# Attention probabilities: scaled by 1/sum inside the product that turns them

## The chip, the cores and the metric

The kernel runs on one core of one Trainium2 chip, a single launch for the whole step. The metric is the device time of one execution in microseconds (us). Before the change, the median of three runs is 1474.03 us.

## What is computed

Two layers of a streaming encoder for 512 prompt frames (one stream) and 8 running streams of 16 new frames each. Every layer has a projection, an attention over keys that an indexer selects, a gated unit, an output projection and a mixture of experts. The change touches the attention alone. Cut to what matters there:

```python
def dsa_attend(q, qi, wi, limit, keys, vals, kidx, topk):
    ...
    _, sel = lax.top_k(score, topk)
    ...
    logits = jnp.einsum('bqhgd,bqkhd->bqhgk', q, k_sel) * (HEAD_DIM ** -0.5)
    logits = jnp.where(valid[:, :, None, None, :], logits, -jnp.inf)
    p = jax.nn.softmax(logits, axis=-1)
    o = jnp.einsum('bqhgk,bqkhd->bqhgd', p, v_sel)
```

The kernel does not gather the selected keys. It adds a mask of large negative numbers to the logits over all keys, so that the softmax gives the others zero.

## The kernel before, in words

All data is float32. The order of the work is written out by hand: each engine has one list of instructions, and semaphores tie the lists together.

**The attention stage.** In each layer it has 40 units: for each of four prompt tiles of 128 queries (tiles 0 to 3, with 128, 256, 384 and 512 keys) 8 heads, and for the 8 streams together (called tile 4, 272 key columns) 8 units. Two units make a pair, so there are 20 pairs: 0 to 3 are tile 0, 4 to 7 tile 1, 8 to 11 tile 2, 12 to 15 tile 3, 16 to 19 the streams. `ATT_UNITS` and `TILE_OF` hold this. Unit n uses the probability buffer `probs[n % 4]` in SBUF.

What happens to pair p, by engine and line:

- PE makes the logits in PSUM (`logits`, lines 913, 915 and 916), two pairs ahead, once DVE has the logits of pair p - 2 out (`p_raw`).
- DVE adds the mask, writes the sums to `probs`, and takes each row's maximum (`masked_logits`, line 1650; line 1658 then scales the two negated maxima, a 128 x 2 tile, and signals `p_raw`). Its buffer must be free: it waits for the turning product of the unit four before (`pt_psum`).
- ScalarE takes the exponential in place and sums it (`exps`, line 1283).
- DVE takes the reciprocals of the two sums (`roots`, line 1663). For the streams it also writes a copy of the 16 own-frame columns, multiplied by the reciprocal and masked by stream, as a third block of 128 columns (line 1668).
- ScalarE multiplies the probabilities by the reciprocals, in place (`normalise`, line 1289), and signals `p_ready` for each unit.
- PE turns each block of 128 x 128 probabilities by a transpose with the identity (`probs_transposes`, line 929): 1, 2, 3, 4 blocks for a unit of tiles 0 to 3, and 3 for a unit of the streams.
- ScalarE moves the turned blocks out of PSUM to SBUF (`probs_out`, line 1299), and PE multiplies them with the values (`values`, lines 942, 953, 964), one pair behind.

PE's list for each p is: logits of p + 2, turning of p, a part of a dense projection (`fill`, line 776, pairs 0 to 14, three or two k-steps in turn: after two, p = 2, 5, 8, 11, 14, a projection is complete), values of p - 1. ScalarE's list for each p is: the completed fill moved out (`proj_out`, line 1219, where the pair before completed one), a finished tile's output moved out (`tile_out`, line 1303, where a tile ended), the turned blocks of p - 1 (line 1299), the scaling of p (line 1289), the exponentials of p + 1 (line 1283). DVE's list is: reciprocals of p, masked logits of p + 1, some rounds of key selection for later tiles (`select`, line 1441), and for p below 10 a step of the layer norm's statistics (`ln_step`, lines 1634 and 1636).

**POOL.** The last step of the layer norm's statistics, at p = 9, lets POOL start: two small instructions, then five 128 x 512 instructions at line 636, then ten multiplications and additions of 128 x 512 at line 640.

**The streams' start.** The logits of pair 16 (line 915) wait for `stream_scores`, which DVE gives when it has done the last round of key selection at p = 13, after line 1658 of pair 14.

After the stage PE goes on with the gate projections (line 743), which start as soon as the last `values` has been issued.

The tile `more` holds the streams' queries in its columns 0 to 512 and 2048 to 2560 during the stage; a weight is loaded into it only when the stage has ended.

Of the kernel before, what the change touches and what calls it, by code (L numbers as in the profile page):

```python
# [17 lines left out]
ALU = mybir.AluOpType  # L18
ACT = mybir.ActivationFunctionType
AX = mybir.AxisListType  # L20

P = 128
DEPTH, D = 2, 1024
SEQ, STREAMS, FRAMES, PAST = 512, 8, 16, 256
# [21 lines left out]
KEYS = [P * (t + 1) for t in range(PT)] + [PAST + FRAMES]  # L46
# [56 lines left out]
def filled(i, L, e):  # L103
# [9 lines left out]
    p_ready=40, pt_psum=40, pt_done=40, pv_done=20, stream_scores=1, o_psum=5, o_done=5, ks_psum=8, ks_done=6, qts_done=2,  # L113
# [11 lines left out]
def prior(name, L):  # L125

    return L * PER_LAYER[name]
# [3 lines left out]
PBUF = 4  # L131
# [4 lines left out]
ATT_UNITS = PROMPT_UNITS + STREAM_UNITS  # L136
# [10 lines left out]
def over(ap, n, axis, shape):  # L147

    return ap.unsqueeze(axis).broadcast_to(shape)


def build(nc, a, o):
    ctx = ExitStack()
    with ctx:
# [56 lines left out]
        qts = [more[:, 2048 * g:2048 * g + 512].rearrange("p (s r) -> p s r", s=4) for g in range(KV)]  # L211


        ki_rep = kt[:, :]
        qis_rep = more[:, 2048:3072].rearrange("p (h c d) -> p h c d", h=IH, c=4)
        kis_rep = more[:, 3072:3200]
# [493 lines left out]
        def _(pe):  # L710
# [22 lines left out]
            for L in range(DEPTH):  # L733
# [185 lines left out]
                def probs_transposes(p):  # L919
                    if p == 0:  # L920
                        pe.wait_ge(qts_done, prior("qts_done", L) + 2)
                    for n in (2 * p, 2 * p + 1):
                        t, j, g = ATT_UNITS[n]
                        pe.wait_ge(p_ready, prior("p_ready", L) + n + 1)
                        if n >= 2:
                            pe.wait_ge(pt_done, prior("pt_done", L) + n - 1)
                        blocks = range(t + 1) if t < PT else (0, 1, 3)
                        for i, c in enumerate(blocks):
                            mm = pe.transpose(banks[2 + n % 2][:, i * P:(i + 1) * P],  # L929
                                              probs[n % PBUF][:, c * P:(c + 1) * P], idm)  # L930
                        mm.then_inc(pt_psum, 1)

                def values(p):
# [256 lines left out]
        def _(act):  # L1190
# [9 lines left out]
            for L in range(DEPTH):  # L1200
# [83 lines left out]
                                   bias=nmx[:, k:k + 1], scale=ATT_SCALE, accum_out=den[:, k:k + 1]).then_inc(p_exp, 1)  # L1284

                def normalise(n):
                    t, k = ATT_UNITS[n][0], n % PBUF
                    act.wait_ge(rden_ready, prior("rden_ready", L) + n // 2 + 1)
                    act.activation(probs[k][:, 0:KEYS[t]], probs[k][:, 0:KEYS[t]], ACT.Copy,  # L1289
                                   scale=rden[:, k:k + 1]).then_inc(p_ready, 1)  # L1290

                def probs_out(n):
                    t = ATT_UNITS[n][0]
# [99 lines left out]
        def _(dve):  # L1393
# [3 lines left out]
            def then(ins):  # L1397

                count[0] += 1
                ins.then_inc(dve_chain, 1)  # L1400
                dve.wait_ge(dve_chain, count[0])
# [171 lines left out]
            for L in range(DEPTH):  # L1573
# [86 lines left out]
                def roots(p):  # L1660
                    t, k = TILE_OF[p], 2 * p % PBUF
                    dve.wait_ge(p_exp, prior("p_exp", L) + 2 * p + 2)
                    ins = V.reciprocal(rden[:, k:k + 2], den[:, k:k + 2])
                    if t == PT:

                        then(ins)
                        for h in range(2):
                            ins = V.scalar_tensor_tensor(probs[k + h][:, 3 * P:4 * P].rearrange("p (b i) -> p b i", b=STREAMS),
                                                         over(probs[k + h][:, PAST:PAST + FRAMES], STREAMS, 1, [P, STREAMS, FRAMES]),
                                                         rden[:, k + h:k + h + 1],  # L1670
                                                         own_of[:, ATT_UNITS[2 * p + h][1], :].unsqueeze(2).broadcast_to([P, STREAMS, FRAMES]),
                                                         ALU.mult, ALU.mult)
                    ins.then_inc(rden_ready, 1)

                turn_rows(PT)
# [176 lines left out]
```

## Time and profile before

| | |
|---|---|
| three runs | 1470.98, 1478.52, 1474.03 us; median 1474.03 |
| profiled execution | 1474.07 us, of which the span from first to last instruction is 1472.3 us |
| busy in the span | PE 89%, PE weight loads 49%, DVE 36%, ScalarE (ACT) 23%, POOL 15% |
| chain that ended last | PE 78%, DVE 5%, DMA 5%, issue 4%, ACT 4% |
| mean granted clock of PE | 0.952 of full speed |

The profile shows one execution. The span is cut to the program's instructions. PE is the matmul engine; PEld are its weight loads, which overlap. A matmul record's end is modelled, so the time from one record's start to the next tells more than a record's length. Idle time before an instruction is put down to what released it. The attention stage is the stretch from 158 to 256 us in layer 0, and from 873 to 972 us in layer 1.

### The profile page before, as it was taken

The numbers are of one execution on the slowest core, as the hardware profiler recorded it, in microseconds if no ns is written. First come the engines' busy times: TensorE is split into PE (matmuls) and PEld (weight loads), VectorE is DVE, ScalarE is ACT, GpSimd is POOL, SyncE is SP. The second block draws the span as 40 slices with busy tenths as digits, with TensorE's granted clock in tenths as the row PEclk, the third lists the DMA queues.
The fourth block names the chain that finished last, engine by engine and source line by source line (L and its number), as shares of the span: only waits on it lengthen the run. The fifth ranks groups of instructions, "written<-read, shape, count | busy, mean of one in ns | idle before, by whom it ended". The sixth has DMA issues, their size and how long they took to land.

```text
span 1472.3 us, 15258 instructions
## 1 busy us (share of the span) xinstructions
PE 1313.5 (89%) x5660; PEld 727.1 (49%) x5660; DVE 535.8 (36%) x1502; ACT 341.9 (23%) x773; POOL 222.1 (15%) x304
## 2 busy tenths in 40 slices
PE   7999898999999995988599999899999999879780
PEld 5654345544444454555475544564444445445550
DVE  1278885110111136222335779631101113442115
ACT  2232466100001100222214236541000020112121
POOL 5011033000000001223231200600000000022313
PEclk9999999999999996999799999999999999979895
DMA  8302102503304315899662210051060060369966
GB/s 236 114 13 59 58 1 70 171 1 103 111 0 167 119 51 204 342 405 374 232 150 66 63 57 1 22 180 40 0 214 1 27 244 29 140 244 409 401 230 236
DMA packets 95483, 205.61 MB, mean 140 GB/s; under 512 B 26464, under 2 KB 35904, under 8 KB 95408
## 3 DMA queue, kind: packets, MB, share of 16 engines
q1 hardware_dynamic: 80800, 178.13, 34.2%
q0 software_dynamic: 14608, 26.49, 5.1%
q8 instruction: 46, 0.75, 0.2%
q14 instruction: 29, 0.24, 0.0%
HBM read 196.29 MB, written 27.78 MB: 152 GB/s over the span
## 4 chain that ended last, share of the span: by engine, by line
PE 78%; DVE 5%; DMA 5%; issue 4%; ACT 4%; PEld 1%; PEldq 1%; POOL 1%; SPq 0%; POOLq 0%; ACTq 0%; DVEq 0%
PE bank L743 34%; PE bank L1025 9%; PE bank L1060 9%; PE bank L1106 6%; DMA uv<-xd,mb 3%; PE bank L1117 3%; PE bank L776 3%; PE bank L1093 2%; PE bank L825 1%; DVE stat L1658 1%; PE bank L1042 1%; PE bank L729 1%; PE bank L929 1%; PE bank L829 1%; PE bank L1101 1%
## 5 line engine op out<-in xcount | busy, mean ns | idle before, releaser
L743 PE MATMUL bank<-ring,xt 128*128 128x512 f32 (+1 forms) x1120 | 433.4, 544 | 8.3 <-DMA ring<-in_w_in 5.5
L743 PEld LDWEIGHTS bank<-ring,xt 128*128 128x128 f32 x1120 | 214.2, 194 | 209.5 <-issue 189.2
L1727 DVE TENSOR_TENSOR scr<-scr,bank 128x512 f32<-128x512 f32 x20 | 13.7, 687 | 368.6 <-PE bank L1025 368.6
L1060 PE MATMUL bank<-ring,xt 128*128 128x512 f32 x320 | 141.0, 595 | 0.0
L539 POOL TENSOR_SCALAR stat<-stat 128x1 f32<-128x1 f32 (+1 forms) x27 | 11.3, 418 | 802.8 <-ACT uv L1193 614.3
L1337 ACT ACTIVATE scr<-bank,stat 128x512 f32<-128x512 f32 x40 | 25.3, 683 | 347.9 <-PE bank L743 347.9
L1060 PEld LDWEIGHTS bank<-ring,xt 128*128 128x128 f32 x320 | 59.5, 191 | 67.8 <-issue 67.8
L776 PE MATMUL bank<-ring,xt 128*128 128x512 f32 x160 | 75.4, 605 | 0.0
L1025 PE MATMUL bank<-ring,att 128*128 128x512 f32 x160 | 72.5, 596 | 2.2 <-ACT sgt L1329 1.8
L1025 PE MATMUL bank<-ring,sgt 128*128 128x512 f32 x160 | 71.9, 593 | 0.0
L743 PE MATMUL bank<-more,xt 128*128 128x512 f32 x160 | 70.3, 593 | 0.0
L1762 DVE TENSOR_TENSOR xt<-bank,gain 128x512 f32<-128x512 f32 x68 | 43.8, 686 | 65.8 <-PE bank L1093 65.7
L1106 PE MATMUL bank<-ring,xt 128*64 128x256 f32 x480 | 66.1, 382 | 0.3 <-issue 0.3
L1441 DVE MAX8 stat<-mb 128x8 f32<-128x256 f32 (+3 forms) x114 | 61.6, 540 | 3.0
L1769 DVE SCALAR_TENSOR_TENSOR xt<-bank,uv,xt 128x128 f32<-128x128 f32 x34 | 11.9, 351 | 134.9 <-ACT xt L1358 134.9
L1441 DVE MATCH_REPLACE8 mb<-stat,mb 128x256 f32<-128x256 f32 (+3 forms) x114 | 59.7, 524 | 0.0
L674 POOL DMA_INDIRECT yd<-scr,mb x34 | 34.1, 1002 | 168.4 <-ACT scr L1367 162.7
L1093 PE MATMUL bank<-ident,uv 128*128 128x128 f32 x272 | 41.6, 300 | 18.9 <-DMA uv<-xd,mb 18.9
L1093 PEld LDWEIGHTS bank<-ident,uv 128*128 128x128 f32 x272 | 35.0, 196 | 43.5 <-issue 32.3
L1025 PEld LDWEIGHTS bank<-ring,att 128*128 128x128 f32 x160 | 30.0, 190 | 41.3 <-issue 39.1
L929 PE MATMUL bank<-ident,scr 128*128 128x128 f32 x208 | 35.1, 293 | 16.4 <-ACT scr L1289 16.4
L743 PEld LDWEIGHTS bank<-more,xt 128*128 128x128 f32 x160 | 30.4, 190 | 38.2 <-issue 38.2
(285 smaller groups left out, 1810.0 us busy)
## 6 DMA issues: line engine op xcount, KB each, us to landing
ring<-in_w_in SPq DMA_DIRECT2D x12, 2048.0 KB, 9.2
ring<-in_w_ed SPq DMA_DIRECT2D x32, 512.0 KB, 18.1
ring<-in_w_eg SPq DMA_DIRECT2D x26, 512.0 KB, 10.0
ring<-in_w_eu SPq DMA_DIRECT2D x26, 512.0 KB, 17.1
ring<-in_w_out SPq DMA_DIRECT2D x4, 2048.0 KB, 12.4
more<-in_w_ed SPq DMA_DIRECT2D x14, 512.0 KB, 11.2
qkv<-in_w_eg SPq DMA_DIRECT2D x12, 512.0 KB, 6.7
qkv<-in_w_eu SPq DMA_DIRECT2D x12, 512.0 KB, 8.1
```

The lines of the kernel that those rows point to most:

```text
L674: pool.indirect_dma_start(out=yd, in_=yout[z], in_offset=None, out_offset=bass.IndirectOffsetOnAxis(ap=index(b, 1, q), axis=0), bounds_che ...
L743: mm = pe.matmul(out, xt[:, k, t * P:(t + 1) * P], rhs[:, k, :], start=(k == 0), stop=(k == KD - 1))
L776: mm = pe.matmul(banks[7][:, :], xt[:, k, t * P:(t + 1) * P], rhs[:, k, :], start=(k == 0), stop=(k == KD - 1))
L929: mm = pe.transpose(banks[2 + n % 2][:, i * P:(i + 1) * P], probs[n % PBUF][:, c * P:(c + 1) * P], idm)
L1025: mm = pe.matmul(b[2 + half_][:, :], src[:, j, t * P:(t + 1) * P], w[:, 4 * half_ + j, :], start=(j == 0), stop=(j == 3))
L1060: mm = pe.matmul(banks[5 + n % 3][:, :], xt[:, k, t * P:(t + 1) * P], w[:, k, :], start=(k == 0), stop=(k == KD - 1))
L1093: mm = pe.transpose(banks[first + k // 4][:, (k % 4) * P:(k % 4 + 1) * P], xin[q][:, k:D:KD], idm)
L1106: mm = pe.matmul(banks[2 + z][BR * h:BR * h + BR, 0:2 * P].rearrange("p (m f) -> p m f", m=2), xin_t[z][:, k, BR * h:BR * h + BR], w[:, :, ...
L1117: mm = pe.matmul(banks[4 + c][BR * h:BR * h + BR, :], hidden_t[z][:, BR * h:BR * h + BR], two[h][1][c] if two[h] is places[PLACES - 1] els ...
L1337: ins = act.activation(scr[:, c0:c0 + 512], banks[4 * (n % 2) + m][:, :], ACT.Sigmoid, scale=rs1[:, n % NT:n % NT + 1])
L1441: make(*args, **kwargs).then_inc(dve_chain, 1)
L1762: V.tensor_tensor(xin_t[z][:, 4 * hf:4 * hf + 4, :], banks[first + hf][:, :].rearrange("p (k r) -> p k r", k=4), gain[:, L, 1, 4 * hf:4 * ...
```

## The change

The pass of ScalarE over the probabilities goes. In its place ScalarE scales the identity by the reciprocals of a unit's sums, one per row, into one of four 128 x 128 tiles `shares`, in `more`. PE multiplies each block of unscaled probabilities with that diagonal tile in an ordinary matmul, where it was a transpose with the identity: the result is the turned block with each query's column scaled. ScalarE waits, before it writes a `shares` tile again, for the turning product of the unit four before. For the streams, DVE's copy of the own-frame columns is no longer multiplied by the reciprocal, and so does not wait for it. No instruction changes its place in any engine's list.

```diff
+        shares = [more[:, 1024 + P * i:1024 + P * (i + 1)] for i in range(PBUF)]
...
                         for i, c in enumerate(blocks):
-                            mm = pe.transpose(banks[2 + n % 2][:, i * P:(i + 1) * P],
-                                              probs[n % PBUF][:, c * P:(c + 1) * P], idm)
+                            mm = pe.matmul(banks[2 + n % 2][:, i * P:(i + 1) * P], probs[n % PBUF][:, c * P:(c + 1) * P],
+                                           shares[n % PBUF], start=True, stop=True)
                         mm.then_inc(pt_psum, 1)
...
                 def normalise(n):
-                    t, k = ATT_UNITS[n][0], n % PBUF
+                    k = n % PBUF
                     act.wait_ge(rden_ready, prior("rden_ready", L) + n // 2 + 1)
-                    act.activation(probs[k][:, 0:KEYS[t]], probs[k][:, 0:KEYS[t]], ACT.Copy,
-                                   scale=rden[:, k:k + 1]).then_inc(p_ready, 1)
+                    if n >= PBUF:
+                        act.wait_ge(pt_psum, prior("pt_psum", L) + n - PBUF + 1)
+                    act.activation(shares[k], ident[:, :], ACT.Copy, scale=rden[:, k:k + 1]).then_inc(p_ready, 1)
...
                     if t == PT:
-
-                        then(ins)
                         for h in range(2):
-                            ins = V.scalar_tensor_tensor(probs[k + h][:, 3 * P:4 * P].rearrange("p (b i) -> p b i", b=STREAMS),
-                                                         over(probs[k + h][:, PAST:PAST + FRAMES], STREAMS, 1, [P, STREAMS, FRAMES]),
-                                                         rden[:, k + h:k + h + 1],
-                                                         own_of[:, ATT_UNITS[2 * p + h][1], :].unsqueeze(2).broadcast_to([P, STREAMS, FRAMES]),
-                                                         ALU.mult, ALU.mult)
+                            ins = V.tensor_tensor(probs[k + h][:, 3 * P:4 * P].rearrange("p (b i) -> p b i", b=STREAMS),
+                                                  over(probs[k + h][:, PAST:PAST + FRAMES], STREAMS, 1, [P, STREAMS, FRAMES]),
+                                                  own_of[:, ATT_UNITS[2 * p + h][1], :].unsqueeze(2).broadcast_to([P, STREAMS, FRAMES]),
+                                                  ALU.mult)
```

## Rows read from the trace of the kernel before

**Rows 1.** The page, busy time: us, share of the span, instructions.

```profile
PE 1313.5 (89%) x5660; PEld 727.1 (49%) x5660; DVE 535.8 (36%) x1502; ACT 341.9 (23%) x773; POOL 222.1 (15%) x304
```

**Rows 2.** Table by stretches, layer 0: us, busy PE, PEld, DVE, ACT, POOL, clock, DMA.

```profile
170.00:180.00 10.00, 8.79 (x36) 3.76 (x35) 9.28 (x28) 5.21 (x18) 0.00 (x0) 1.00 0.01 2
```

**Rows 3.** View of line 929, whole span: durations ns min/median/max; idle before it (us, times).

```profile
L929 PE MATMUL bank<-ident,scr x208: 272/273/477, 161.6 to 970.3; 128*128 128x128 f32 x104
...
  ACT scr L1289: 42.7, 56
```

**Rows 4.** Timeline of PE after the stage: start us, us, instruction, xcount.

```profile
263.51 4.63 PE L987 MATMUL bank<-uv,ring 128*128 128x128 f32 x40
...
275.21 2.35 PE L994 MATMUL bank<-ident,uv 128*128 128x128 f32 x20
```

**Rows 5.** View of line 1289, ScalarE's pass.

```profile
L1289 ACT ACTIVATE scr<-scr,stat x80: 385/521/732, 161.0 to 969.5; 128x128 f32<-128x128 f32 x16, 128x256 f32<-128x256 f32 x16, 128x384 f32<-128x384 f32 x16, 128x512 f32<-128x512 f32 x16
```

**Rows 6.** Timeline of PE, layer 1: turning of pairs 4, 5, 6, 9, 11, 12, 13.

```profile
892.99 0.65 PE L929 MATMUL bank<-ident,scr 128*128 128x128 f32 x4
...
898.28 0.83 PE L929 MATMUL bank<-ident,scr 128*128 128x128 f32 x4 [0.87 <-ACT scr L1289]
...
902.55 0.83 PE L929 MATMUL bank<-ident,scr 128*128 128x128 f32 x4 [0.29 <-ACT scr L1289]
...
917.11 1.05 PE L929 MATMUL bank<-ident,scr 128*128 128x128 f32 x6 [0.97 <-ACT scr L1289]
...
927.78 0.87 PE L929 MATMUL bank<-ident,scr 128*128 128x128 f32 x6
...
932.52 1.27 PE L929 MATMUL bank<-ident,scr 128*128 128x128 f32 x8 [0.28 <-ACT scr L1289]
...
939.50 1.27 PE L929 MATMUL bank<-ident,scr 128*128 128x128 f32 x8 [1.08 <-ACT scr L1289]
```

**Rows 7.** Timelines of DVE and POOL, layer 1: line 1658 of pairs 13, 14; line 640.

```profile
929.82 0.17 DVE L1658 TENSOR_SCALAR stat<-stat 128x2 f32<-128x2 f32 x1
...
935.98 9.30 DVE L1658 TENSOR_SCALAR stat<-stat 128x2 f32<-128x2 f32 x1
...
932.95 12.31 POOL L640 TENSOR_TENSOR uv<-uv,ring 128x512 f32<-128x512 f32 x10
```

**Rows 8.** Timelines, layer 0: PE pairs 4, 11, 14, 15, 16's logits; DVE; POOL.

```profile
177.97 0.84 PE L929 MATMUL bank<-ident,scr 128*128 128x128 f32 x4 [0.42 <-ACT scr L1289]
...
212.96 0.87 PE L929 MATMUL bank<-ident,scr 128*128 128x128 f32 x6
...
232.55 0.70 PE L915 MATMUL bank<-qkv,more 128*128 128x272 f32 x2 [3.01 <-DVEq L1708]
...
234.46 1.04 PE L929 MATMUL bank<-ident,scr 128*128 128x128 f32 x8
...
240.28 1.04 PE L929 MATMUL bank<-ident,scr 128*128 128x128 f32 x8
...
215.00 0.33 DVE L1658 TENSOR_SCALAR stat<-stat 128x2 f32<-128x2 f32 x1
...
221.16 9.83 DVE L1658 TENSOR_SCALAR stat<-stat 128x2 f32<-128x2 f32 x1
...
218.66 12.31 POOL L640 TENSOR_TENSOR uv<-uv,ring 128x512 f32<-128x512 f32 x10
```

**Rows 9.** Layer 1: PE's pair 16 logits, pair 15 turning; table by stretches (clock 0.91).

```profile
946.83 0.70 PE L915 MATMUL bank<-qkv,more 128*128 128x272 f32 x2 [2.47 <-DVEq L1708]
...
956.24 1.04 PE L929 MATMUL bank<-ident,scr 128*128 128x128 f32 x8
...
940.00:950.00 10.00, 7.53 (x40) 4.84 (x39) 8.09 (x12) 4.74 (x12) 5.92 (x6) 0.91 0.07 28
```

**Rows 10.** Timeline of PE, layer 0: turning of pairs 18 and 19.

```profile
250.78 0.96 PE L929 MATMUL bank<-ident,scr 128*128 128x128 f32 x6 [1.02 <-ACT scr L1289]
...
253.71 0.96 PE L929 MATMUL bank<-ident,scr 128*128 128x128 f32 x6 [1.13 <-ACT scr L1289]
```

## The prediction

> **What bounds the kernel now.** I read the page first. PE is busy for 89% of the span [rows 1], so the question is whether the attention stage, about 98 us in each layer (158 to 256 us and 873 to 972 us), also runs at PE's pace. The table by stretches says that early in the stage it does not quite: between 170 and 180 us DVE is busy for 9.28 of 10 us and PE for 8.79 [rows 2]. The view of one line then shows how the turned product meets ScalarE's pass: line 929 has 208 matmul records, one for each 128 x 128 block of probabilities in two layers, and PE stood idle before it for 42.7 us in 56 places until ScalarE's pass at line 1289 had ended [rows 3]. That is what the change can hope for. The timeline shows what this idle time is. Some of it is absorbed slack, because DVE paces the copy. Some of it hangs on a chain that PE itself starts: its fill ends, ScalarE moves that fill out, moves the turned blocks out, scales, and only then does PE go on. Such a wait moves with PE and hides nothing.
>
> The last thing to see is the largest wait of the stage. In layer 0 POOL runs ten adjacent multiplications and additions (line 640) from 218.66 to 230.97 us. DVE's tiny instruction at line 1658, which makes the negated maxima of pair 14, starts at 221.16 and takes 9.83 us, until POOL is through; the one before it, at 215.00, took 0.33 [rows 8]. Layer 1 is the same: 9.30 us, ending at 945.28 when POOL ends at 945.26 [rows 7]. I call this being **caught**. Behind it PE waits 3.01 us in layer 0 and 2.47 us in layer 1 for pair 16's logits [rows 8, 9]. Which of DVE's line-1658 instructions is caught depends on a race between PE's pace and POOL's start, and the change alters PE's pace.
>
> **The change part by part.**
>
> *ScalarE's pass* becomes a 128 x 128 copy in every tile. The pass takes 385 ns at 128 columns, 521 in the middle and 732 at 512 [rows 5], so the first copy of a pair is ready earlier by nothing in tile 0, 0.13 us in tile 1 (0.51 to 0.385), some 0.24 in tile 2 (between the two), 0.34 in tile 3 and 0.14 for the streams. ScalarE is no bound; the gain counts only where PE waits for it, and there the second unit's copy, which now holds PE up for some 0.18 us inside the pair (0.83 against 0.65 us for four blocks, [rows 6]), stops mattering too. The added wait of ScalarE for the turned product four units back costs nothing: ScalarE has by then already moved that very product out. The new tile lies in a buffer that is loaded only after the stage.
>
> *PE's product.* A transpose is one record: 20 of them took 2.35 us, so with a last record of 0.273 us they follow each other every 0.109 us. An ordinary 128 x 128 float32 product is two records, since line 987 has 40 for its 20 products in a layer, and they took 4.63 us, one each 0.112 us [rows 4]. So a block costs 0.223 us in place of 0.109: **0.114 us more**. With 2, 4, 6, 8 and 6 blocks in a pair of tiles 0, 1, 2, 3 and the streams, a pair gains 0.23, 0.46, 0.69, 0.92 and 0.69 us of PE time; 104 blocks make 11.9 us in a layer.
>
> *DVE's masked copy* for the streams loses its wait on the reciprocal and one operand, at most some 0.1 us in each of four pairs a layer. I count it with the stream credit below.
>
> **Layer 1 up to the race.** Tile 0 is DVE's; I carry 0.13 us out of it. Pair 4 starts at 892.99 without a wait: shift 0.13 + 0.46 = 0.6. Pairs 5 and 6 wait 0.87 and 0.29 us for ScalarE chains that PE starts, so the shift goes through and each adds 0.46 - 0.13 - 0.18 = 0.15: 0.9. Pair 7 adds 0.46, pair 8 adds 0.69, pair 9 (a wait of 0.97, the same kind) 0.69 - 0.24 - 0.18 = 0.27, pair 10 adds 0.69: **3.0 us** [rows 6]. Pair 11's product then begins at 930.8 instead of 927.78. DVE's masked pass of pair 13 needs that product out of its buffers. Before, its line 1658 began 2.04 us after the product (929.82, [rows 7]). Now the first unit is ready 0.34 later, and the second arrives 0.67 after the first instead of inside DVE's 0.61 us, another 0.06: 2.44 us. So line 1658 of pair 13 would start at 933.25, while POOL's line 640 starts at 932.95 [rows 7]. POOL's start does not move: it follows DVE's selection, which needs no PE result that is late by then. **Pair 13 is caught, by about 0.3 us.**
>
> **Layer 0.** There pair 4 did wait, 0.42 us, for a copy that DVE paced [rows 8], and takes up the first 0.45 us. The shift at pair 11 is 2.55, line 1658 starts at 212.96 + 2.55 + 2.44 = 217.95, and POOL at 218.66 [rows 8]: **not caught, by 0.7 us.**
>
> **The sum.** Layer 0: from pair 11 to the end of pair 13 the shift grows to 2.55 + 0.69 + 2 x (0.92 - 0.34 - 0.19) = 4.0 us; the idle 3.01 us in front of pair 16's logits take that much back, leaving 1.0. Pairs 14 to 19 add 2 x 0.92 + 4 x 0.69 = 4.6; the waits at pairs 18 and 19, 1.02 and 1.13 us [rows 10], and some 0.3 of shorter copies come off. Layer 0 ends **3.2 us** later.
>
> Layer 1, caught: line 1658 of pair 13 ends at 945.28. Before, in layer 0, the release at 230.99 was followed 3.47 us later by its pair's product (234.46); so pair 13's product starts at 948.75. From one pair's product to the next, PE needs 6.8 us (939.50 to 946.83 less 2.47 idle, with the 1.91 us of stream logits, 232.55 to 234.46) and 5.82 us (234.46 to 240.28) [rows 6, 8, 9], now 0.7 and 1.0 more: pair 15 starts at 963.1 against 956.24 [rows 9], 6.85 late. The rest, as in layer 0, is 0.92 + 4 x 0.69 - 2.15 - 0.3 = 1.2. That makes 8.1. In layer 1 the granted clock fell to 0.91 after the 2.47 us of idleness, and 946.83 to 956.24 took 9.41 us against 7.73 in layer 0 [rows 8, 9]; PE now stands idle longer there, so if the dip comes back another 1 to 1.7 us are lost: 8.1 to 9.8, of which I take **8.7**, since layer 0's 3.01 us of idleness saw no dip. The two layers run one after the other and PE is the chain on both sides, so their shifts add: 3.2 + 8.7 = 11.9 us. The profiled execution took 1474.07 us (span 1472.3), practically the median of 1474.03. Forecast: **1486.0 us**. Half a per cent, 7.4 us, is about what a measurement of this kernel can tell from no change.
>
> **A rule against the rows.** The rows show DVE held for 9.83 and 9.30 us, through the rest of ten instructions of 1.23 us each on POOL (12.31 us in all, [rows 7]). The Trainium skill (SBUF — State Buffer, Who interferes with whom) says that of a DVE instruction in a two-port mode and a POOL instruction, whoever issues first holds the shared port pair for the whole instruction and the other blocks; read so, DVE would get in after one POOL instruction, 1.23 us at most. By that rule the catch in layer 1 would cost about 1 us and the sum would be near rival A's. The trace disagrees twice over, so I go by it.
>
> **The rivals.**
>
> *A. Neither layer is caught.* The margin in layer 1 is 0.3 us, and the 34 blocks of pairs 4 to 10, at 10 ns of error each, are 0.34. Then layer 1's shift of 4.5 us meets 2.47 of idleness and ends, by the same steps, at 2.0 + 4.6 - 2.45 = 4.2, or 2.5 if the dip goes with the idle time. Total 5.7 to 7.4: about **1480.6**. For it: POOL starts 0.7 us later in layer 0. Against: all extra product time lies ahead of the race.
>
> *B. Both are caught.* Layer 0's release at 230.99 leads by the same steps to pair 15 at 248.8 against 240.28, 8.5 late, and 9.7 at the end: 9.7 + 8.7 = 18.4, **1492.5**. For it: first products after a wait may start more slowly. Against: 0.7 us of margin.
>
> *C. Not slower: the product costs what the transpose did.* If a block stayed one record, the copies' credit would be all that counts; up to pair 13 POOL's end swallows it, and the streams keep some 0.5 us a layer: **1473**. It decides if a block takes under about 0.13 us. Against: every ordinary float32 product of the trace has two records.
>
> **How the numbers follow.** Forecast 0.52, A 0.28, B 0.12, C 0.05, something else 0.03. A lies below 7.4 us a little more often than not, and C is no change: same 0.30; the forecast, B and the rest of A: slower 0.66; faster 0.04. The range takes in A's lower part and B: 1477.5 to 1493.5.
>
> **What would show it.** Line 929's successor with 416 records instead of 208; ScalarE's pass near 385 ns throughout; in layer 1 a line-1658 instruction of some 11 to 12 us that begins right after POOL's line 640, one pair earlier than before, and PE idle 4 us and more behind it; in layer 0 the long one still on pair 14, and PE hardly idle before pair 16's logits. I am wrong if the products do not double, if POOL's start moves along with PE, or if the long DVE instruction sits on the same pair in both layers.

## The result, and the profile after

| | median | runs |
|---|---|---|
| before | 1475.77 us | 1470.98 to 1478.52, 4 runs |
| changed | 1492.6 us | 1483.93, 1492.01, 1493.18, 1493.62 |

Changed over before: 1.011, 95% interval 1.0079 to 1.0142. That is slower by more than the noise, inside the range, 6.6 us above the forecast and at rival B's 1492.5. The profiled execution took 1493.18 us (span 1491.4).

The busy times on the page answer to [rows 1], the chain's line below them to the table that stands with the kernel before.

```profile
PE 1339.1 (90%) x5868; PEld 750.6 (50%) x5868; DVE 538.9 (36%) x1502; ACT 330.3 (22%) x773; POOL 221.2 (15%) x304
...
PE 83%; DVE 5%; DMA 4%; issue 3%; ACT 3%; PEldq 1%; POOL 0%; PEld 0%; SPq 0%; POOLq 0%; ACTq 0%; DVEq 0%
```

PE has 208 records more, and 25.6 us more work. Lines have moved by up to three: 929 is now 930, 1289 is 1292, 1658 is 1660, 640 is 641. The views of the product and of ScalarE's copy answer to [rows 3, 5]. The first line is from the view of line 929 before: DVE's masked pass waited for the product for 1.4 us, in 3 places.

```profile
  DVE scr L1650: 1.4, 3
```

```profile
L930 PE MATMUL bank<-more,scr x416: 272/275/583, 162.1 to 994.0; 128*128 128x128 f32 x139
...
  ACT more L1292: 27.3, 28
...
  DVE scr L1652: 26.4, 20
  ACT ring L1301: 18.3, 22
```

```profile
L1292 ACT ACTIVATE more<-ident,stat x80: 384/401/416, 161.5 to 992.5; 128x128 f32<-128x128 f32 x80
```

The records doubled, and the copy is at its one-block price. PE's wait for ScalarE fell from 42.7 to 27.3 us, as was hoped. The lines "who waited" show the product late: DVE's masked pass (line 1652, before it was 1650) stood idle for 26.4 us until a product had ended, where it had been 1.4.

The stage is read from its first logits to the first gate projection behind it. Before, the two stages took 98.42 us (158.14 to 256.56) and 99.73 us (872.80 to 972.52); now 110.73 us (158.62 to 269.35) and 111.24 us (885.00 to 996.23). That is 12.3 and 11.5 more, 23.8 in all. The spans differ by 19.1 only, since the rest of the span came out at 1269.5 against 1274.2 us. In the executions profiled here, of all kernels that compute the same, that rest lies anywhere between 1268.3 and 1275.7 us, and the changed kernel alone has 1269.5 in one execution and 1272.5 in another (after_again), so a part of any difference of a few us between two single profiles is no effect of an edit. The stages compare far better than the spans.

The timelines of layer 0 in the changed kernel answer to [rows 8]: PE (pair 11's product and fill; logits and product from 231 us on), DVE, POOL.

```profile
217.47 1.60 PE L930 MATMUL bank<-more,scr 128*128 128x128 f32 x12
...
231.51 1.13 PE L914 MATMUL bank<-kt,sgt 64*128 64x512 f32 x4 [3.45 <-DVE stat L1660]
...
234.80 3.78 PE L930 MATMUL bank<-more,scr 128*128 128x128 f32 x16 [2.16 <-ACT more L1292]
...
213.98 0.17 DVE L1660 TENSOR_SCALAR stat<-stat 128x2 f32<-128x2 f32 x1
...
219.96 11.50 DVE L1660 TENSOR_SCALAR stat<-stat 128x2 f32<-128x2 f32 x1
...
208.86 10.32 POOL L637 TENSOR_SCALAR uv<-uv,stat 128x512 f32<-128x512 f32 x5
219.16 12.27 POOL L641 TENSOR_TENSOR uv<-uv,ring 128x512 f32<-128x512 f32 x10
```

The row at 219.96 is the one to find. It is pair 13's instruction now, not pair 14's: it began 0.8 us after POOL's ten, was held for 11.50 us, and pair 15's logits (231.51) waited for it. Layer 1 answers to [rows 7].

```profile
946.58 11.52 DVE L1660 TENSOR_SCALAR stat<-stat 128x2 f32<-128x2 f32 x1
...
945.78 12.29 POOL L641 TENSOR_TENSOR uv<-uv,ring 128x512 f32<-128x512 f32 x10
...
961.45 3.78 PE L930 MATMUL bank<-more,scr 128*128 128x128 f32 x16 [1.22 <-ACT more L1292]
```

Again 0.8 us late. Both layers are caught. The table by stretches (columns as in [rows 2], the clock third from the end) shows PE's clock around it.

```profile
158.00:168.00 10.00, 7.51 (x32) 4.28 (x32) 7.05 (x30) 6.70 (x22) 0.00 (x0) 0.83 0.66 210
...
228.00:238.00 10.00, 4.39 (x21) 3.50 (x20) 8.78 (x21) 5.56 (x14) 4.09 (x4) 0.76 0.07 26
```

PE is busy for 4.39 of 10 us beside the catch, and the granted clock falls; the 16-record product behind it takes 3.78 us. The same product before the catch, at 222.63, took 2.05. The first row, at the start of the stage, matters too (below).

### The profile page after: what moved, and what is told of

Its sections match the earlier page's. It is cut to its first block, busy times and chain, and to the rows that moved or that the text cites. A ratio compares the mean times of both kernels' runs of the same rounds, so it can differ in the third digit from the quotient of the medians.

```text
span 1491.4 us, 15746 instructions
## 1 busy us (share of the span) xinstructions
PE 1339.1 (90%) x5868; PEld 750.6 (50%) x5868; DVE 538.9 (36%) x1502; ACT 330.3 (22%) x773; POOL 221.2 (15%) x304
## 4 chain that ended last, share of the span: by engine, by line
PE 83%; DVE 5%; DMA 4%; issue 3%; ACT 3%; PEldq 1%; POOL 0%; PEld 0%; SPq 0%; POOLq 0%; ACTq 0%; DVEq 0%
PE bank L744 33%; PE bank L1026 9%; PE bank L1061 9%; PE bank L1107 7%; PE bank L1118 4%; PE bank L930 3%; PE bank L777 3%; DMA uv<-xd,mb 2%; PE bank L1094 2%; DVE stat L1660 2%; PE bank L826 1%; PE bank L1043 1%; PE bank L730 1%; PE bank L943 1%; DVE x L1785 1%
## 5 line engine op out<-in xcount | busy, mean ns | idle before, releaser
L930 PE MATMUL bank<-more,scr 128*128 128x128 f32 x416 | 60.6, 297 | 11.1 <-ACT more L1292 10.9
L930 PEld LDWEIGHTS bank<-more,scr 128*128 128x128 f32 x416 | 54.1, 204 | 27.4 <-ACT more L1292 16.3
L1768 DVE SCALAR_TENSOR_TENSOR xt<-bank,uv,xt 128x128 f32<-128x128 f32 x34 | 11.9, 351 | 134.1 <-ACT xt L1360 134.1
L1107 PEld LDWEIGHTS bank<-ring,xt 128*64 128x64 f32 x480 | 41.1, 140 | 22.9 <-issue 6.9
```

The source lines that it names most:

```text
L930: mm = pe.matmul(banks[2 + n % 2][:, i * P:(i + 1) * P], probs[n % PBUF][:, c * P:(c + 1) * P], shares[n % PBUF], start=True, stop=True)
L1107: mm = pe.matmul(banks[2 + z][BR * h:BR * h + BR, 0:2 * P].rearrange("p (m f) -> p m f", m=2), xin_t[z][:, k, BR * h:BR * h + BR], w[:, :, ...
```

## The experiments

The theory: two records for a block make PE late, so that pair 13's scaled maxima lose a race against POOL's line 640, and the hold is most of the loss. (The last clause will not stand.) The first rival: the products alone cost it, since 104 blocks by 0.114 us make 11.9 us a layer, which is also what the stages lost. A second: ScalarE's copies and their waits do. All stages in one table (us; "held" is the small DVE instruction held, by pair, layer 0 / layer 1):

| kernel | layer 0 | layer 1 | held | time over before |
|---|---|---|---|---|
| before | 98.42 | 99.73 | pair 14: 9.83 / 9.30 | |
| changed | 110.73 | 111.24 | pair 13: 11.50 / 11.52 | 1.011 [1.0079, 1.0142] |
| after_again | 111.29 | 110.83 | pair 13: 11.52 / 11.51 | 1.0121 [1.0098, 1.0143] |
| after_min | 103.73 | 102.27 | selection: 4.80 / 5.88 | 1.0018 [0.9998, 1.0038] |
| after_late | 103.42 | 103.73 | none | 1.002 [1.0001, 1.0038] |
| after_late0 | 103.41 | 111.28 | none / pair 13: 11.51 | 1.0069 [1.0045, 1.0093] |
| after_gap | 103.72 | 103.49 | none | 1.0025 [1.0011, 1.0039] |
| after_turned | 99.17 | 99.49 | pair 14: 10.85 / 10.70 | not comparable |
| before_caught | 106.81 | 107.42 | pair 13: 10.91 / 10.91 | 1.0087 [1.0058, 1.0117] |
| before_product | 110.95 | 111.84 | pair 13: 12.07 / 11.30 | 1.0175 [1.016, 1.0189] |
| before_wait | 101.22 | 99.76 | pair 14: 9.85 / 9.35 | 1.0005 [0.999, 1.0019] |
| before_late | 95.37 | 95.02 | none | 0.9951 [0.9936, 0.9966] |
| before_self | 95.39 | 95.04 | none | 0.9956 [0.994, 0.9972] |
| before_gap | 95.39 | 95.56 | none | 0.9948 [0.9932, 0.9965] |

### The small instruction taken away (after_min)

The masked pass of the changed kernel writes negated, scaled logits, so that its minimum is the bias at once and nothing is left to scale.

```diff
...
-   scale=1.0, scalar=NEG, op0=ALU.add, op1=ALU.max, accum_out=mx[:, k + h:k + h + 1])
+   scale=-ATT_SCALE, scalar=-NEG, op0=ALU.add, op1=ALU.min, accum_out=nmx[:, k + h:k + h + 1])
...
-   V.tensor_scalar(nmx[:, k:k + 2], mx[:, k:k + 2], -ATT_SCALE, None, ALU.mult).then_inc(p_raw, 1)
+   V.nop().then_inc(p_raw, 1)
...
-   bias=nmx[:, k:k + 1], scale=ATT_SCALE, accum_out ...
+   bias=nmx[:, k:k + 1], scale=-1.0, accum_out ...
```

> The changed kernel without the instruction that the race is about: DVE's masked pass now leaves the negated, scaled logits and takes their minimum, which is the exponential's bias, so the 128 x 2 scaling of the maxima goes. Theory (the loss is mainly a lost race: POOL's ten additions and multiplications hold that small instruction of pair 13 for 11.5 us, in both layers): nothing is held before the streams' selection, the loss falls to the products' own price less what is hidden, about 3 us a layer: 1479 to 1483 us. Rival (the 104 products a layer at 0.114 us more, 11.9 us a layer, are the whole loss and the race is beside the point): 1489 to 1494 us.

Measured: 1477.04 us, ratio 1.0018, below the theory's band and far below the rival's. The stages are 7.0 and 9.0 us shorter than in the changed kernel with every product and copy still in them, so the products are not the whole loss: so much hangs on that one 128 x 2 instruction. The stages are still 5.3 and 2.5 us longer than before. Something else was held in its place, the last step of the key selection, in layer 0 from 224.87 until POOL's end at 229.51:

```profile
224.87 4.80 DVE L1443 TENSOR_SCALAR mb<-mb 128x272 f32<-128x272 f32 x1
...
217.17 12.34 POOL L641 TENSOR_TENSOR uv<-uv,ring 128x512 f32<-128x512 f32 x10
```

### POOL made to wait for pair 13 (after_late)

```diff
+                            if step == 1 and t == 0:
+                                pool.wait_ge(p_raw, prior("p_raw", L) + 14)
                             pool.wait_ge(ln_done, prior("ln_done", L) + NT * (step - 1) + t + 1)
```

> The changed kernel, with POOL made to wait before its ten multiplications and additions until DVE has given pair 13's maxima, some 1 us. Nothing else differs. Theory: the race is won in both layers again, pair 14 is held as before the change, PE waits little: 1479 to 1484 us. Rival (products alone): no change, 1489 to 1494 us.

Measured: 1476.68 us, ratio 1.002. The timelines of DVE and POOL in layer 0:

```profile
219.41 0.17 DVE L1662 TENSOR_SCALAR stat<-stat 128x2 f32<-128x2 f32 x1
...
225.21 0.68 DVE L1662 TENSOR_SCALAR stat<-stat 128x2 f32<-128x2 f32 x1
...
226.94 0.32 DVE L1445 TENSOR_SCALAR mb<-mb 128x272 f32<-128x272 f32 x1
...
219.66 12.41 POOL L643 TENSOR_TENSOR uv<-uv,ring 128x512 f32<-128x512 f32 x10 [0.97 <-DVE stat L1662]
```

The race is won and the time is back at 1.002 of before, though the stages are still 5.0 and 4.0 us longer than before; POOL's ten begin only 1.0 us later in the stage (61.54 us after its start; in the changed kernel 60.54). But pair 14's instruction, which the theory had held as before, began in the middle of POOL's ten and was through after 0.68 us, and the time came out below the theory's band. No theory so far says why it was not held. That became the question of the runs below.

### The catch without the products (before_caught)

```diff
                     then(ins)
+                    if p == 13:
+                        dve.wait_ge(ln_done, prior("ln_done", L) + NT + 1)
                     V.tensor_scalar(nmx[:, k:k + 2], mx[:, k:k + 2], -ATT_SCALE, None, ALU.mult).then_inc(p_raw, 1)
```

> The kernel before, with transposes, but the race lost on purpose: DVE waits before the scaling of pair 13's maxima until POOL has done the first of the ten. Theory: it is then held until POOL's last, 11 us, and pairs 13 to 15 come 6.8 us later in each layer, 9 with the clock's fall: 1488 to 1494 us. By the rule that a held instruction gets in after the one POOL instruction that runs, it is held some 1.2 us and the time is that of before, within 3 us: 1475 to 1479. Rival (products alone): at most some 3 us a layer: 1475 to 1482.

Measured: 1488.52 us, ratio 1.0087; the stages are 8.4 and 7.7 us longer than before with not one product changed. PE's timeline in layer 0:

```profile
231.12 2.08 PE L913 MATMUL bank<-kt,sgt 64*128 64x512 f32 x4 [8.63 <-DVE stat L1660]
234.73 1.97 PE L929 MATMUL bank<-ident,scr 128*128 128x128 f32 x8 [1.53 <-ACT scr L1289]
236.49 3.61 PE L776 MATMUL bank<-ring,xt 128*128 128x512 f32 x6
```

PE's wait is 8.63 us, and the three steps behind it take 2.08, 1.97 and 3.61 us where the timelines elsewhere have 1.13, 1.27 and 2.74. In this execution idleness was paid twice. The held instruction came in behind the first of the ten and waited for the tenth, so the rule of one POOL instruction falls here, and so does the rival.

### The two halves of the change (after_turned, before_product)

after_turned keeps the copies, waits and shorter DVE work and takes the transpose back:

```diff
-   mm = pe.matmul(banks[2 + n % 2][:, i * P:(i + 1) * P], probs[n % PBUF][:, c * P:(c + 1) * P],
-                  shares[n % PBUF], start=True, stop=True)
+   mm = pe.transpose(banks[2 + n % 2][:, i * P:(i + 1) * P],
+                     probs[n % PBUF][:, c * P:(c + 1) * P], idm)
```

> The changed kernel with the transposes put back: ScalarE still makes the diagonal of reciprocals, and waits as in the change, but PE turns with the identity. It leaves out the scaling by the reciprocals. Theory: without the products' price the race is won as before, and the shorter copies give at most 1 us a layer: 1472 to 1477. Rival (ScalarE's new copy, its wait or its new tile cost the time): 1485 us or more.

Measured: 1695.41 us. Its unscaled rows change what the experts get (the rest of its span is 1495.6 us), so its stages alone compare: 99.17 and 99.49 us, within 0.8 of before, and pair 14 held as before.

before_product does the reverse: the kernel before, ScalarE's pass kept, with the product by the identity.

```diff
-   mm = pe.transpose(banks[2 + n % 2][:, i * P:(i + 1) * P],
-                     probs[n % PBUF][:, c * P:(c + 1) * P], idm)
+   mm = pe.matmul(banks[2 + n % 2][:, i * P:(i + 1) * P], probs[n % PBUF][:, c * P:(c + 1) * P],
+                  idm, start=True, stop=True)
```

> The kernel before with one edit: the turned blocks by an ordinary product with the identity, ScalarE's pass over the probabilities kept. My theory (two records for a block make PE late for the race; the copies on ScalarE have no part in it): both layers caught on pair 13, line 1658 of 11 to 12 us, stages of 110 to 113 us, time 1490 to 1498 us. Rival (half or more of the loss comes from ScalarE's new copies and their waits): stages under 105 us and 1478 to 1484 us.

Measured: 1498.57 us, ratio 1.0175, a little above the expected band; stages of 110.95 and 111.84, both caught. So the products make the race lost, and the second rival falls. All that ScalarE's shorter pass gives back is 0.2 and 0.6 us of stage, the first between two stages whose clock differed at their start (1.00 here, 0.83 in the change). The times lie further apart than the stages (1498.57 here, 1492.6 for the change); two of nine executions of the changed kernel were some 7 us shorter than the others, none of these five was. How much of the gap that explains is open.

### The catch that the kernel before already had (before_wait, before_late)

The edit of after_late in the kernel before: in before_wait with the same 14, pair 13's maxima, which are ready long before POOL begins; in before_late with 15, pair 14's.

```diff
+                            if step == 1 and t == 0:
+                                pool.wait_ge(p_raw, prior("p_raw", L) + 15)
```

> The kernel before, with one wait added ahead of POOL's line 640: for pair 13's negated maxima, which had been ready at 215.33 us when POOL began at 218.66, so nothing should move. My theory (whichever comes first, a small DVE instruction that begins within POOL's ten is held to their end): pair 14's instruction of line 1658 takes 9.8 and 9.3 us again, the stages 98 and 100 us, the time is within 0.5% of before. Rival (the run after_late let such an instruction in after 0.68 us because a wait stands in POOL's train, not because of its timing): it takes under 1.3 us here too, PE's 3.01 and 2.47 us of idleness go, and the time falls by 4 to 7 us.

> The kernel before, POOL's line 640 waiting for pair 14's negated maxima, one pair later than in before_wait, so that POOL begins at about 221.4 us and pair 14's instruction is not held. My theory (the hold is what PE's 3.01 and 2.47 us of idleness cost, with the clock's dip in layer 1): the stages take 95 to 97 us, the time is 1466 to 1471 us, faster than both kernels. Set against the changed kernel with nothing held (103.42 and 103.73 us in after_late), it gives the products' price without a catch: 7 to 8 us a layer. Rival (that idleness is slack that something else would have filled): stages of 98 to 100 us and no change in time.

Measured: before_wait 1473.42 us, ratio 1.0005; before_late 1464.16 us, ratio 0.9951. In before_wait nothing moved, and pair 14 was held for 9.85 and 9.35 us: a wait that stands in the program, already met, does nothing.

```profile
222.04 9.85 DVE L1660 TENSOR_SCALAR stat<-stat 128x2 f32<-128x2 f32 x1
...
209.25 10.33 POOL L636 TENSOR_SCALAR uv<-uv,stat 128x512 f32<-128x512 f32 x5
219.55 12.31 POOL L642 TENSOR_TENSOR uv<-uv,ring 128x512 f32<-128x512 f32 x10
```

Its layer 0 shows by accident what the clock costs. PE idled for 3.01 us as in [rows 8], but this time the clock fell to 0.72 in 228:238, where the kernel before had 1.00 there, and the stage was 101.22 instead of 98.42 us: 2.8 us for the clock alone. The kernel before first, then before_wait:

```profile
228.00:238.00 10.00, 6.88 (x50) 4.57 (x50) 6.93 (x18) 5.86 (x14) 3.63 (x4) 1.00 0.07 28
...
228.00:238.00 10.00, 6.99 (x32) 4.74 (x31) 6.86 (x13) 5.12 (x12) 4.52 (x5) 0.72 0.08 28
```

In before_late POOL's ten begin 2.7 us later in the stage than before (63.25 us after its start, before 60.52). DVE and POOL in layer 0:

```profile
220.16 0.17 DVE L1660 TENSOR_SCALAR stat<-stat 128x2 f32<-128x2 f32 x1
...
227.14 0.80 DVE L1660 TENSOR_SCALAR stat<-stat 128x2 f32<-128x2 f32 x1
...
220.41 12.41 POOL L642 TENSOR_TENSOR uv<-uv,ring 128x512 f32<-128x512 f32 x10 [2.74 <-DVE stat L1660]
```

Nothing is held, and the stages are 3.05 and 4.71 us shorter than before. This is faster than both kernels. It also splits the change's loss. Without a hold the products cost 103.42 - 95.37 = 8.05 and 103.73 - 95.02 = 8.71 us. These two kernels' stages began at different clocks (0.83 in after_late, 1.00 in before_late); after_gap and before_gap below, with one and the same edit and all four stages begun at 0.83, give 8.33 and 7.93. The hold costs 3.05 and 4.71 us in the kernel before (4.2 in layer 1 against before_gap, which began at 0.83 too), 110.73 - 103.42 = 7.31 and 111.24 - 103.73 = 7.51 in the changed one. So of 12.3 and 11.5 us, 8.05 and 8.71 are products and 4.3 and 2.8 are a dearer catch. So the clause that the hold is most of the loss is wrong, and the first rival was half right: the products are the larger part of the difference. The hold costs 7.4 us a layer in the changed kernel, but the kernel before was paying for one of its own.

### One layer at a time (after_late0)

Against after_late:

```diff
-                            if step == 1 and t == 0:
+                            if step == 1 and t == 0 and L == 0:
```

> The changed kernel, with POOL's line 640 waiting for pair 13's negated maxima in layer 0 only. My theory (each layer's catch stands alone): layer 0 as in after_late, 103 to 104 us with no long line 1660, layer 1 as in the changed kernel, 111 us and 11.5 us; time 1483 to 1486 us. Rival (the loss in layer 1 follows from layer 0's): both stages near 103.5 us and 1477 us.

Measured: 1483.01 us, ratio 1.0069, stages of 103.41 and 111.28 us, as the theory had it: each layer stands alone. The stages show that, the time does not: the six runs lie at 1477.96 to 1480.08 and at 1485.93 to 1490.41, three and three, and the median falls between, where no run lies. A race in layer 1 that is lost in some executions only would give two such groups, and the profiled execution, at 1490.41, is one that lost it. But no execution of the lower group was profiled, and of nine executions of the changed kernel itself only two were shorter, so this is not shown.

### What a standstill of POOL does (before_self, before_gap, after_gap)

The wait of line 640 is made longer: in before_self the five multiplications wait until all of line 636 has ended (first edit), in before_gap and after_gap each of the ten waits until the one ahead of it has ended (second).

```diff
-   pool.wait_ge(ln_done, prior("ln_done", L) + NT * (step - 1) + t + 1)
+   pool.wait_ge(ln_done, prior("ln_done", L) + (NT if step == 1 else NT * (step - 1) + t + 1))
```

```diff
-   pool.wait_ge(ln_done, prior("ln_done", L) + NT * (step - 1) + t + 1)
+   pool.wait_ge(ln_done, prior("ln_done", L) + NT * step + t)
```

> The kernel before; POOL waits once, ahead of the ten of line 640, for its own five instructions of line 636 to have ended, which it has to stand still for. It tells what let small DVE instructions in after under 1 us in after_late and before_late, where POOL had stood still for DVE just ahead of the ten, while the wait of before_wait, already met, changed nothing. Theory S (a standstill of POOL ahead of the ten is what does it): pair 14's line 1658 takes under 1.3 us, stages of 95 to 97 us, time 0.4 to 0.6% under before. Theory D (it has to do with DVE's own instruction coming just ahead, so that DVE had the last turn): 9 to 10 us again, stages of 98 to 102 us, no change in time.

> The kernel before; POOL waits ahead of each of the ten for its own instruction ahead to have ended, so that no two overlap. Before, each started 0.03 us before the end of the one ahead of it. Theory G (the hold lasts because POOL's instructions overlap and never leave a gap): pair 14's line 1658 gets in after the instruction under way, under 1.4 us; POOL's ten take 12.5 to 14 us; stages of 95 to 97 us, time 0.4 to 0.6% under before. Rival (the hold does not depend on gaps between POOL's instructions): 9 us and more, no change in time.

> The same edit in the changed kernel. Theory G: pair 13's line 1660 under 1.4 us, stages of 103 to 105 us, time 0.0 to 0.4% over before, as in after_late. Rival: 11 to 12 us and more, stages of 110 to 112 us, time 1.0 to 1.2% over before.

Measured: 1465.89, 1467.11 and 1478.28 us; ratios 0.9956, 0.9948 and 1.0025. No instruction is held beyond 1.08 us in any of them. In before_self one wait is enough, as DVE and POOL show in layer 0:

```profile
221.42 0.17 DVE L1658 TENSOR_SCALAR stat<-stat 128x2 f32<-128x2 f32 x1
...
228.40 0.63 DVE L1658 TENSOR_SCALAR stat<-stat 128x2 f32<-128x2 f32 x1
...
208.62 10.32 POOL L636 TENSOR_SCALAR uv<-uv,stat 128x512 f32<-128x512 f32 x5
219.02 12.44 POOL L640 TENSOR_TENSOR uv<-uv,ring 128x512 f32<-128x512 f32 x10
```

Compare with the rows of before_wait above. There line 636 ends at 219.58 and the ten begin at 219.55, before it has ended; here it ends at 218.94 and they begin at 219.02. The standstill of 0.08 us came from POOL's own result, not from DVE, so theory D falls and S holds. Theory G asked for gaps inside the train; they are not needed. All 28 stages of the fourteen profiles obey this. In 17 the ten began 0.02 us before the end of line 636, and the TENSOR_SCALAR of DVE that came within them was held to their end, every time. In 11 they began 0.08 us or more behind it, and of the 30 that came none took over 1.08 us: all 30 ended 0.02 to 0.18 us behind the end of the POOL instruction under way when they began. Why that one moment decides for the whole train is open.

One comparison more can be made here. after_gap and before_gap have the same edit and no hold, and their medians lie 11.2 us apart (1478.28 and 1467.11). The change is a loss without any catch, too.

### The spread of the changed kernel (after_again)

The kernel unaltered.

> The changed kernel unaltered, for the spread of its executions. In its profiled execution both layers were caught by 0.8 us, and PE's clock had fallen to 0.83 at the start of both stages, which put pair 11's product 1.4 us later than in the stage of after_min that had no such fall (57.66 us after the stage's start against 59.12). My theory (the clock at the stage's start decides the race where it is close, so a stage that starts without the fall is not caught): the executions fall into groups about 8 us apart, near 1477, 1485 and 1493 us, most of them in the upper two; if the profiled one has a stage with a pair 11 near 57.7 us, that stage has no line 1660 of 11 us on pair 13 and is 103 us or less long. Rival (the catch does not hang on that): all executions within 3 us of 1492, and any stage without the fall is caught too.

Measured: 1485.8, 1490.95, 1491.88, 1493.61 and 1496.32 us; ratio 1.0121. The profiled one has both catches, and both falls of the clock, as the stages' first 10 us show:

```profile
157.00:167.00 10.00, 7.78 (x33) 4.15 (x31) 7.88 (x33) 6.22 (x22) 0.00 (x0) 0.83 0.64 210
888.00:898.00 10.00, 7.78 (x33) 4.54 (x34) 7.71 (x32) 6.54 (x22) 0.00 (x0) 0.83 0.67 211
```

With the first four runs, two of nine lie near 1485 us and the rest between 1490 and 1497, so the rival's band does not hold either; the group at 1477 did not come. No stage of the changed kernel itself was profiled without the fall, so that its absence saves a layer is argued, not shown. The next section gives the rows for it. The nearest stage on record speaks for care: layer 0 of before_product began at 1.00 and was caught all the same, by 0.26 us.

```profile
218.74 12.07 DVE L1658 TENSOR_SCALAR stat<-stat 128x2 f32<-128x2 f32 x1
...
218.48 12.29 POOL L640 TENSOR_TENSOR uv<-uv,ring 128x512 f32<-128x512 f32 x10
```

That kernel keeps ScalarE's longer pass and the 128 x 2 instruction, and its pair 11 comes 0.61 us later (58.27 us after the stage's start) than in the stage of after_min without the fall.

## Why the prediction was right, and where not

The direction, the doubled records and the kind of catch were right. The number lies in the range because rival B, which had a chance of 0.12, came true; the forecast's own outcome, with 0.52, did not. By one of its own signs the account was wrong: the long DVE instruction sits on pair 13 in both layers.

**The products: right in kind, a little small.** Four records took 0.65 us, now eight take 1.16; six took 0.87 [rows 6], now twelve take 1.60. That is 0.51 and 0.73 more, where 0.46 and 0.69 were counted. ScalarE's copy is 384 to 416 ns, as counted, and the wait that was added to ScalarE cost nothing that the rows show.

**"Tile 0 is DVE's; I carry 0.13 us out of it": wrong.** After the stage's start, pair 4's product begins 21.07 us into layer 1 instead of 20.19 (892.99 - 872.80, [rows 6]): 0.88 late. Both stages had the low clock at their start. From the product of pair 1 to that of pair 4 it is now 12.34 us, before 11.63 in the same state: the 0.71 is three products of a pair, at full price. So PE, not DVE, paces tile 0 where the clock was low at the start. Where it was not the step holds: layer 0 of before_product has pair 4 at 19.82, with products, and the kernel before at 19.83.

**Layer 0, "not caught, by 0.7 us": the step that failed.** Two of its terms held: POOL's ten began 60.54 us after the stage's start (before 60.52), and line 1660 came 2.49 us after pair 11's product (counted 2.44). The shift of that product did not: 58.85 against 54.82 us after the start, 4.03 instead of 2.55. The clock accounts for most of it. In the kernel before, the stretch 158:168 of layer 0 ran at 1.00, in the changed one at 0.83 (its row stands above).

```profile
158.00:168.00 10.00, 7.48 (x32) 3.69 (x32) 7.50 (x31) 6.46 (x22) 0.00 (x0) 1.00 0.65 210
```

PE's timeline of the changed kernel, layer 0, shows it in the fills of pairs 0 and 1:

```profile
162.06 1.20 PE L930 MATMUL bank<-more,scr 128*128 128x128 f32 x4 [1.68 <-ACT more L1292]
163.04 3.70 PE L777 MATMUL bank<-ring,xt 128*128 128x512 f32 x6
...
167.10 0.71 PE L930 MATMUL bank<-more,scr 128*128 128x128 f32 x4
167.65 2.74 PE L777 MATMUL bank<-ring,xt 128*128 128x512 f32 x6
...
179.44 1.16 PE L930 MATMUL bank<-more,scr 128*128 128x128 f32 x8
```

The same fill takes 3.70 us at 163.04 and 2.74 at 167.65. Such a fall is not peculiar to the change: layer 1 of the kernel before had it too. Whether the change makes it likelier is open. In layer 0 the first 10 us of the stage ran at 0.83 in all seven profiles of kernels made from the changed one, and in one of seven made from the kernel before; in layer 1 in six and in five. In the kernel before little of the fall was left at pair 11: 54.99 us after the start in layer 1, against 54.82 in layer 0 without it and 54.46 and 54.48 in layer 1 of before_late and before_self, which began at 1.00. PE's waits for ScalarE took most of it up: at pairs 3 and 4 they were 0.80 and 0.42 us without the fall, 0.40 and none with it. In the changed kernel pair 4 has no wait (the row at 179.44), and pair 3's is the same either way (0.40 us with the fall, 0.45 in the stage of after_min without it), so nothing takes the fall up. Pair 3 in the kernel before, layer 0 and layer 1:

```profile
173.36 0.62 PE L929 MATMUL bank<-ident,scr 128*128 128x128 f32 x2 [0.80 <-ACT scr L1289]
...
888.86 0.62 PE L929 MATMUL bank<-ident,scr 128*128 128x128 f32 x2 [0.40 <-ACT scr L1289]
```

The run after_min has one layer of each kind, as the table by stretches shows near the start of its two stages:

```profile
158.00:168.00 10.00, 8.36 (x24) 4.14 (x24) 8.32 (x32) 5.98 (x26) 0.00 (x0) 0.83 0.60 203
877.00:887.00 10.00, 8.26 (x34) 4.17 (x35) 8.30 (x31) 5.74 (x26) 0.00 (x0) 1.00 0.60 201
```

With the fall, pair 11's product comes 59.12 us after the stage's start, without it 57.66. The second is 2.84 later than in layer 0 of the kernel before: close to the 2.55 of the forecast. With 2.49 us more, an estimate, line 1660 would come at 60.15, before POOL's 60.54. So the layer-0 step seems near the truth for a stage without the fall, with a margin of 0.4 us instead of 0.7, and the forecast took the state of one profiled execution for a property of the layer. This rests on a stage of layer 1 of another kernel, one without the 128 x 2 instruction; it is not shown on the changed kernel.

**Layer 1, "caught by 0.3 us": right, late by 0.8.** The shift at pair 11 was 4.11 against 3.0, for the same reason (between layers 1 that both began at 1.00, after_min's and before_late's, it is 57.66 - 54.46 = 3.20); POOL also began 0.63 us later in its stage, against the forecast's "does not move", which was one of its signs of being wrong. In layer 0 POOL did not move.

**The price of a catch: right in kind, the clock too cheap.** The forecast had layer 1 end 8.7 us late; it is 11.5. Up to pair 13's product the steps hold: 3.35 us after the release (counted 3.47). From there to pair 15's it took 16.98 us (961.45 to 978.43) where 14.35 were counted. The term is the dip, taken at some 0.6 us: one product took 3.78 us for 2.05 and the fill behind it 3.78 for 2.74, 2.8 us together. (The logits ahead of that stretch took 2.08 for 1.13.) In layer 0 the same stretch took 16.79 us, where rival B had left the clock out: 12.3 us late at the end against its 9.7.

**The sum.** 11.9 us was forecast, 18.4 by rival B, and the stages lost 23.8. The profiled span lost 19.1, because the rest of it was 4.7 us shorter, and the median 16.8. So B's time came out although B's stages were 5.4 us too short: two errors that offset each other, which is luck.

**The rule against the rows.** The Trainium skill (SBUF — State Buffer, Who interferes with whom) says that of a DVE instruction in a two-port mode and a POOL instruction, whoever issues first has the shared pair for the whole instruction and the other blocks; read as the forecast read it, a blocked DVE instruction gets in after the POOL instruction under way. The forecast went by the rows, and the changed kernel bears that out, 11.50 and 11.52 us through the rest of ten instructions of 1.23. But the rows of the kernel before were only one of two cases: in after_late, layer 0 of after_late0, before_late, before_self and both gap runs the hold lasted at most 1.08 us and ended with the POOL instruction under way, as the rule has it.

## What to carry to other kernels

A pass moved from an engine with time to spare into a matrix product is not free where PE sets the pace: look at how many records the product takes, and at what else its lateness decides. Where a row shows a tiny instruction of one engine lasting through another engine's train, mend that first; here one wait of POOL for its own result, ahead of its train (before_self), took 0.4% off the kernel before, and such waits ahead of each of the ten (after_gap) took the changed kernel from 1.1% over the kernel before to 0.25%. Mend it in both kernels before judging a change: with both mended this one still costs 11.2 us. A margin under 1 us in a race should be given as a chance over the clock's states, not read off one execution.

## What was not expected of the hardware

- A POOL train held DVE's TENSOR_SCALAR for all of its rest (4.80 to 12.07 us), or for at most 1.08 us, by whether POOL stood still for as little as 0.08 us ahead of the train. Other DVE instructions in the train were not held: the masked pass took 0.69 us in the changed kernel at 219.23, after POOL had begun, and a reciprocal 0.17 us in the kernel before at 219.69.
- The same 3.01 us of idleness left PE's clock at 1.00 in one execution and brought it to 0.72 in another, and that was worth 2.8 us.
- Of an early fall of the clock the kernel before kept at most 0.6 us at pair 11 and after_min, made from the changed one, 1.5 us, because no wait of PE took it up there.
